# Layer-0 convolution hand-over sent in two parts ahead of the residual reload, and the last token tile finished by column halves

**Trace summary.** The page is one execution under the profiler, slowest core; times in us unless marked ns, Lnnn a source line. Parts: engine busy times, 40 slices in busy tenths (PEclk is TensorE's granted clock), DMA queues, the critical chain, the costliest instruction groups (busy, mean ns, idle before and its releaser), DMA issues.

```text
span 1998.7 us, 27744 instructions; the slowest of 8 cores (1968.8 to 1998.7 us)
## 1 busy us (share of the span) xinstructions
PE 1687.6 (84%) x10144; PEld 812.6 (41%) x10144; DVE 983.5 (49%) x1598; ACT 591.1 (30%) x831; POOL 83.8 (4%) x112
## 2 busy tenths in 40 slices
PE   1497863885799999999887988997789999999985
PEld 0134532532344444444344444443334444444442
DVE  1346671475453435444565556564634433453456
ACT  1335551473521010103333232423542111111132
POOL 1000010000000000000000000001000000000000
PEclk8689986887899999999998999999989999999997
DMA  9864598113432305422055753346240302240012
GB/s 169 144 188 72 82 170 204 53 42 126 64 43 49 53 12 85 64 43 43 13 115 109 120 155 85 106 98 160 101 85 1 64 1 32 41 78 10 1 65 105
DMA packets 106601, 162.37 MB, mean 81 GB/s; under 512 B 3264, under 2 KB 80832, under 8 KB 102210
## 3 DMA queue, kind: packets, MB, share of 16 engines
q0 software_dynamic: 79696, 104.48, 30.6%
q1 hardware_dynamic: 26772, 56.12, 8.9%
HBM read 214.07 MB, written 27.72 MB: 121 GB/s over the span
## 4 chain that ended last, share of the span: by engine, by line
PE 65%; DVE 11%; DMA 9%; ACT 8%; issue 6%; DVEq 0%; ACTq 0%; SPq 0%; POOLq 0%
PE PS L443 61%; PE PS L452 4%; DMA Wada<-w_ada 2%; DMA X<-xp 2%; ACT L464 1%; DMA scr_b<-BBR 1%; ACT HF L464 1%; DMA scr_z<-ZT 1%; DVE ST L1376 1%; DVE X L480 1%; DVE gTM L480 1%; DVE gRS L486 1%; DVE fRS L486 1%; ACT HB L464 1%; ACT H L464 1%
## 5 line engine op out<-in xcount | busy, mean ns | idle before, releaser
L443 PE MATMUL PS<-HF,Wg 128*128 128x512 bf16 x1408 | 342.6, 387 | 32.7 <-ACT HF L464 31.9
L443 PE MATMUL PS<-HF,Wu 128*128 128x512 bf16 x1408 | 334.9, 381 | 0.0
L443 PE MATMUL PS<-HID,Wd 128*128 128x512 bf16 x1408 | 314.9, 380 | 13.2 <-DVE HID L468 11.8
L468 DVE TENSOR_TENSOR HID<-SGT,PS 128x512 bf16<-128x512 f32 x176 | 120.7, 687 | 407.8 <-PE PS L443 375.6
L480 DVE SCALAR_TENSOR_TENSOR X<-PS,MOD,X 128x512 f32<-128x512 f32 x384 | 261.8, 744 | 104.1 <-PE PS L443 104.0
L464 ACT ACTIVATE SGT<-PS 128x512 f32<-128x512 f32 x176 | 104.9, 597 | 692.8 <-PE PS L443 632.3
L443 PEld LDWEIGHTS PS<-HF,Wg 128*128 128x128 bf16 x1408 | 138.8, 99 | 203.5 <-issue 46.4
L443 PEld LDWEIGHTS PS<-HID,Wd 128*128 128x128 bf16 x1408 | 136.2, 98 | 180.6 <-issue 20.9
L443 PEld LDWEIGHTS PS<-HF,Wu 128*128 128x128 bf16 x1408 | 138.4, 98 | 169.3 <-issue 5.9
L443 PE MATMUL PS<-HB,Wpw 128*128 128x512 bf16 x512 | 123.0, 401 | 36.2 <-DMA Wpw<-w_pw 22.6
L443 PE MATMUL PS<-Wv,H 128*128 128x512 bf16 x512 | 123.8, 385 | 19.1 <-DVE MOD L468 13.7
(11 more groups left out here) (181 smaller groups left out, 1438.9 us busy)
## 6 DMA issues: line engine op xcount, KB each, us to landing
Wada<-w_ada POOLq DMA_DIRECT2D x24, 1024.0 KB, 11.1
Wgu<-scr_wu POOLq DMA_DIRECT2D x12, 1024.0 KB, 5.3
Wgo<-scr_wo POOLq DMA_DIRECT2D x12, 1024.0 KB, 5.5
X<-xp SPq DMA_DIRECT2D x10, 1024.0 KB, 13.9
Wg<-w_gate POOLq DMA_DIRECT2D x10, 1024.0 KB, 11.1
Wu<-w_up POOLq DMA_DIRECT2D x10, 1024.0 KB, 12.5
Wd<-w_down POOLq DMA_DIRECT2D x10, 1024.0 KB, 9.7
yp<-X SPq DMA_DIRECT2D x16, 512.0 KB, 2.9
```

Of the source, the lines that this page charges most:

```text
L443: ins = pe.matmul(out, lhsT=l, rhs=r, start=(first and i == 0), stop=(last and i == n - 1))
L468: return S.comp('dve', lambda v, o=out, a=in0, b=in1, op=op: v.tensor_tensor(out=o, in0=a, in1=b, op=op), reads, writes)
```

**Starting point.**

| what (core 7) | value |
|---|---|
| spans of the 8 cores | 1968.8 to 1998.7 us |
| busy: PE, DVE, ACT | 1687.6, 983.5, 591.1 us (84%, 49%, 30%) |
| chain that ended last, by engine | PE 65%, DVE 11%, DMA 9%, ACT 8%, issue 6% |
| PE idle until BBC<-scr_b landed | 38.7 us, once |
| PE idle until ZR<-scr_z landed, at 285.3 us | 13.4 us, once |
| X<-xp, pieces of 1024 KB | x10, 13.9 us median from issue to landing |
| yp<-X, pieces of 512 KB | x16, 2.9 us median from issue to landing |

**Task.**

```python
for i in range(DEPTH):                       # DEPTH = 2
    sh1, sc1, g1, sh2, sc2, g2 = jnp.split(cs @ w_ada[i] + b_ada[i], 6, axis=-1)
    h = modulate(rmsnorm(x, norm_mix_g[i]), sh1, sc1)
    if i == 0:
        out = conv_module(h, ...)            # 1024->2048, GLU, depthwise conv of 31 rows,
                                             # layernorm, silu, 1024->1024
    else:
        out = gmlp_module(h, ...)
    x = x + g1[:, None, :] * out
    h = modulate(rmsnorm(x, norm_ffn_g[i]), sh2, sc2)
    x = x + g2[:, None, :] * (silu(h @ w_gate) * (h @ w_up)) @ w_down
return rmsnorm(x, final_norm_g)              # d_model 1024, d_ff 2816
```

**Change tried.** In the convolution phase `back` now makes one BBC tile for each group of four channel chunks. For both halves the first group is sent as soon as its four chunks are done, and a new `finish_half` sends the second group and only then reloads the residual, by tile and four chunks. For the first half it runs right after `ln0`, ahead of the first `c_gen(1)` steps; the release of the w_pw1 slots, on which FFN weights follow, stands after four of these steps. The copy cssc moves behind the second half. In layer 1 the last FFN unit of the last tile goes through `last_down`: the rest of tile 2's final task first, then the down projection, the statistics and the final norm by halves of 256 columns.

```diff
@@ ffn_tile
+        if release:
+            last_down(T, l, wd, bd, HID, B_HID, n)
+            return
         for m0 in (0, 4):
...
+    def last_down(T, l, wd, bd, HID, B_HID, n):
+        W = NT // 2
+        BG.finish('f%d' % (NTI - 2))
+        RSTD, B_RS = place("fRS", KBX(53.5), [128, 2, W], parts=2)
+        SQ, B_SQ = place("fSQ", KBX(57.5), [128, 2, KC, W], BF16, parts=4)
...
+        def down(h, m0):
+            banks = [ps_next() for _ in range(4)]
+            for mi in range(4):
+                m = m0 + mi
+                mm_group(PS[:, banks[mi], 0:W], [(wd[:, hc, m * 128:(m + 1) * 128], HID[:, hc, cols[h]]) for hc in range(n)],
+                         [bd, B_HID], [B_PS[banks[mi]]])
+                stt(T.xc[m][:, cols[h]], PS[:, banks[mi], 0:W], modcol(l, 5, m), T.xc[m][:, cols[h]], ALU.mult, ALU.add,
+                    [B_PS[banks[mi]], B_MOD[l][5], b_x[m][h]], [b_x[m][h]])
+            act(SQ[:, h, m0:m0 + 4, :], T.x3[:, m0:m0 + 4, cols[h]], AF.Square, [b_x[m][h] for m in range(m0, m0 + 4)],
+                [B_SQ[2 * h + m0 // 4]])
+
+        def stats(h):
+            b = ps_next()
+            mm_group(PS[:, b, 0:W], [(ONESB[:, :], SQ[:, h, c, :]) for c in range(KC)], [B_SQ[2 * h:2 * h + 2], B_ID],
+                     [B_PS[b]])
+            act(RSTD[:, h, :], PS[:, b, 0:W], AF.Sqrt, [B_PS[b]], [B_RS[h]], bias=EPS, scale=1.0 / D)
+            recip(RSTD[:, h, :], RSTD[:, h, :], [B_RS[h]], [B_RS[h]])
+
+        def out(h):
+            for c in range(KC):
+                stt(T.xc[c][:, cols[h]], T.xc[c][:, cols[h]], ppc('fng', c), RSTD[:, h, :], ALU.mult, ALU.mult,
+                    [b_x[c][h], B_PP, B_RS[h]], [b_x[c][h]])
+                if c % 2 == 1:
+                    S.dma('sp', yp_d[:, c - 1:c + 1, T.t0 + h * W:T.t0 + (h + 1) * W], T.x3[:, c - 1:c + 1, cols[h]],
+                          reads=[b_x[c - 1][h], b_x[c][h]])
+        down(0, 0)
+        down(0, 4)
+        down(1, 0)
+        stats(0)
+        down(1, 4)
+        out(0)
+        stats(1)
+        out(1)
@@ ln_gen
-                if h == 1 and c % 4 == 3:
-                    back(1, c // 4)
-                if c % 2 == 1:
-                    S.dma('sp', X[:, c - 1:c + 1, h * 1024:(h + 1) * 1024], xp_d[:, c - 1:c + 1, h * 1024:(h + 1) * 1024],
-                          writes=ta.xb[c - 1:c + 1] + tb.xb[c - 1:c + 1])
+                if c == 3:
+                    back(h, 0)
...
+        def finish_half(h):
+            back(h, 1)
+            for T in (pt[2 * h], pt[2 * h + 1]):
+                for c in (0, 4):
+                    S.dma('sp', X[:, c:c + 4, T.t0:T.t0 + NT], xp_d[:, c:c + 4, T.t0:T.t0 + NT], writes=T.xb[c:c + 4])
...
@@ conv_phase, after the last b_gen
         steps(b3, 1)
+        for _ in ln0:
+            pass
+        finish_half(0)
+        steps(c1, 4)
         for h in range(4):
             AR.release(('pw1', h))
-        back(0, 0)
-        for _ in ln0:
-            pass
-        back(0, 1)
+        steps(c1, 2)
         S.dma('sp', csp_d[:, :, :], ZL[:, :, :], reads=[B_ZL])
-        steps(c1, 6)
-        S.dma('sp', cssc_d[:, :, :], sc_d[:, 1:CTX, :])
...
@@ after ln1, between the first two FFN tiles
+        finish_half(1)
+        S.dma('sp', cssc_d[:, :, :], sc_d[:, 1:CTX, :])
...
```

More of the change, by code:

```diff
@@ L743, in ffn_tile @@
             tick()
-        if release:
+        if u == len(FUNITS) - 1 and T.idx == NTI - 1:
             AR.release(('g', l, u))
@@ L764, in ffn_tile @@
             mid(1)
+    def last_down(T, l, wd, bd, HID, B_HID, n):
[3 more added lines that the diff above has]
+        SQ, B_SQ = place("fSQ", KBX(57.5), [128, 2, KC, W], BF16, parts=4)
+        b_x = [[Buf("XT%d_%d" % (m, h)) for h in range(2)] for m in range(KC)]
+        for m in range(KC):
+            for h in range(2):
+                b_x[m][h].w = T.xb[m].w
+                b_x[m][h].r = list(T.xb[m].r)
+        cols = [slice(h * W, (h + 1) * W) for h in range(2)]
+        def down(h, m0):
[29 more added lines that the diff above has]
+        out(1)
     def ffn_sample(l, u, T, st, part):
@@ L813, in ffn_phase @@
                     last_tile(tiles[i])
+                if lastu and l == 1 and i == NTI - 1:
+                    pass
                 if u > 0 or i not in done:
@@ L816, in ffn_phase @@
                              mid=((lambda part, u=u: ffn_sample(l, u, samp, st, part)) if i == (2 if u == 0 and done else 1) else None),
-                             release=(lastu and i == NTI - 1))
+                             release=(lastu and l == 1 and i == NTI - 1))
                 it += 1
@@ L822, in ffn_phase @@
                 AR.release((k, l, u))
-        if last_tile is not None:
+        if last_tile is not None and l == 0:
             last_tile(tiles[-1])
@@ L1018, in back @@
             R_, B_R = BBR[h]
[L1019 to L1022, removed]
+            C_, b_ = place("BBC", KBX((0 if h == 0 else 28.5) + 8 * k), [128, 4, 4, 256], BF16)
+            BBC.setdefault(h, []).append((C_, b_))
             bd = BD[2 * h + k]
@@ L1026, in back @@
                   R_[:, :, 4 * k:4 * k + 4, :].rearrange("p b c s -> p b (c s)"), reads=[B_R[k]], writes=[b_bd])
-            S.dma('sp', C_[:, :, 4 * k:4 * k + 4, :].rearrange("p q c s -> p q (c s)"), bd, reads=[b_bd], writes=[B_C[k]])
+            S.dma('sp', C_.rearrange("p q c s -> p q (c s)"), bd, reads=[b_bd], writes=[b_])
         TTP = []
         def e_gen(T):
-            C_, B_C = BBC[T.idx // 2]
+            CB = BBC[T.idx // 2]
             TT2 = [place("TT", KBX(78.5 + 2 * i), [128, NT]) for i in range(2)] if T.idx % 2 == 0 else TTP[0]
@@ L1039, in e_gen @@
                 mm_group(PS[:, b, :].rearrange("p (q s) -> p q s", q=4),
-                         [(v[:, kc, o:o + 128], C_[:, :, kc, s0:s0 + 128]) for kc in range(KC)],
-                         [wb] + B_C, [B_PS[b]])
+                         [(v[:, kc, o:o + 128], CB[kc // 4][0][:, :, kc % 4, s0:s0 + 128]) for kc in range(KC)],
+                         [wb, CB[0][1], CB[1][1]], [B_PS[b]])
                 TT_, B_TT = TT2[m % 2]
@@ L1516, in build_program @@
     ffn_phase(1, last_tile=ffn1_last)
-    BG.finish('f%d' % (NTI - 1))
     S.final_wait('sp')
```

**Estimate beforehand.** TensorE was taken to stand still for a chain of transfers, the DMA engines 84% busy. BBC 24 us earlier less 3 us gives 21 net; 1997 - 21 - 2 is about 1974 us, range 1963 to 1985.

**Outcome.** The kernel now needs 1.2% less time.

The changed kernel took 1972.78 us (median of 4 runs, 1972.04 to 2085.33) against 1996.78 us before (1996.02 to 1998.49). The longest run was one in which one half of the chip ran at a lower clock; such runs are left out of every ratio in this document, though not out of the medians. The ratio, after to before, is 0.9877 with a 95% interval of 0.9858 to 0.9897: 24 us faster. The profiled execution took 1972.97 us and is shown on its slowest core, core 0, with a span of 1971.4 us; before it was core 7 with 1998.7 us.

What follows compares the result with a forecast made beforehand.

Steps and rivals of the forecast that it cites:

- BBC about 24 us earlier, because both order and bytes count: Convolution hand-over: with fewer bytes ahead and half of BBR sent early, BBC lands about 24 us earlier, 21 us net.
- One scr_b leaves the end of the chain, worth 13 to 15 us: Transfers before the BBC matmuls: sending BBR's first half before the second scr_z takes one scr_b off the tail, 13 to 15 us.
- The long scr_z shrinks from 25 to about 15 us: Second scr_z before BBC: the freed queue shortens it from 25 to about 15 us, though BBC's first part goes ahead.
- the way to a slower kernel: SyncE's queue stands on BBC's first part until scr_b lands; with scr_z still 25 us, about 2001 us; slower given 0.04.
- The first additions wait 3 us for the residual: Behind BBC: the residual now lands after it, so the first additions wait some 3 us, leaving 21 us net.
- The end gains 2 us: Kernel end: reciprocal (3.4 us) and eight outputs (5.4 us) halved in length, half overlapping the last down projections; 2 us gained.
- The second half's transfers give nothing: Convolution's second half: its transfers were not waited for before, so moving them was given no gain.
- Moving the slot release in the program does not hold the weight loads: Weight loads ahead of BBC: they stay there, because their queue waits only for the slots' readers.

**Why the prediction was right, and where its terms were off.**

The main cause of the gain is that the first half's 4 MB of residual no longer travel ahead of the convolution's last hand-over, for which TensorE stands still. With the residual put ahead again and all else as in the changed kernel, the stage from the last matmul of the first projection (`b_gen`) to the first matmul on BBC, the input of the second one, grew from 47.9 to 63.6 us (65.6 before the change; means of eight cores), and the time was 0.9982 of before instead of 0.9877. The copy cssc, which moved in the same change, was put back in no run. With the residual ahead it stayed moved, and there it and the early first part together made the stage only 2.0 us shorter than before.

The forecast was 1974 us; it took 1972.78. The mechanism was right, though the bytes ahead of BBC carried nearly all of the gain and the order of the transfers little. That the sum came so close is partly luck, for errors in its terms offset each other: BBC came less early than forecast, a cost of 3 us was not paid, and the end gave 1 us more. In the mean the cores' spans fell by 20.6 us, where the forecast was 23. Its terms:

- *BBC about 24 us earlier, because both order and bytes count.* It was 21.5 us earlier on the slowest core and 18.2 in the mean of all cores (348.8 to 330.6 us). The term was somewhat too large, and its split did not hold.
- *One scr_b leaves the end of the chain, worth 13 to 15 us.* This is the step that was mis-sized. With the first part sent late again and the residual behind, the stage was 50.9 us against 47.9: 3 us, where the same convolution phase differs by 1.4 us between two profiles, and the intervals of the two times overlap. The reason is in the chain of the changed kernel. SyncE issues in order, and its queue stands 19.3 us on the first scr_b so that BBC's first part may follow it; the second scr_z, which has been ready since about 289 us, is issued at 302.8 us. What the early part saves at the end it mostly takes away here.
- *The long scr_z shrinks from 25 to about 15 us.* It took 14.8 us, but began 13 us later and landed 2.6 us later than before. The forecast named this stall as the way to a slower kernel; half of it came about. What outweighed it came behind: with no residual piece between them and no cssc copy beside BBC, scr_b and BBC took 7.8 and 6.6 us, before 14.7 and 13.2 for the two scr_b and 9.3 for BBC.
- *The first additions wait 3 us for the residual.* They did, and it cost nothing. VectorE's timeline of the changed kernel shows what they waited for (the 27.04 us are all of its idle time, most of it the wait for BBC):

```profile
340.64 1.30 DVE L468 TENSOR_TENSOR X<-X,TT 128x512 f32<-128x512 f32 x2 [27.04 <-DMA X<-xp]
```

  The first addition starts 7.3 us after the first BBC matmul, before 4.6 us. TensorE went on meanwhile, for ScalarE takes the products out of PSUM (into TT) ahead of the additions: its first two such operations run at 336.8 and 338.5 us, before the first addition. The stage from the first BBC matmul to the first FFN matmul is 64.0 us against 64.1.
- *The end gains 2 us.* It gained 3.1 us in the mean (33.6 to 30.5), and with the old end put back it was 33.7 us again. The term was sized somewhat low.
- *The second half's transfers give nothing.* So it was: the stretch from the first FFN matmul to the last SGT, which holds them, took 1536.7 us before and 1537.4 after in the mean.
- *Moving the slot release in the program does not hold the weight loads.* True: they were issued at 273, 286, 287 and 295 us, before at 273, 286, 289 and 300. How much that left lying shows with the loads made to wait for BBC: the stage fell to 29.2 us and the ratio to 0.9820.

The Trainium skill says in "DMA: Bandwidth & Descriptors", section "Issuing engines are not separate DMA queues", that transfers started by different engines run on the same 16 DMA engines and interleave. The traces agree: a 1 MB scr_b issued by SyncE took 19.3 us while weights issued by GpSimd were in flight, and 7.5 us with those weights held back.

**What to carry to other kernels.**

Where an engine stands still for a chain of transfers while the DMA engines are busy throughout, look first at which bytes in flight nobody needs yet, and put them behind; the order of the needed ones came second here (15 us against 2 to 3). Sending a part early through a queue that issues in order delays all that stands behind its wait, so look for the transfer that becomes ready meanwhile. A line moved in the program holds back a load on another engine's queue only if that queue has a wait that says so; read it from the issue times.

**What had not been expected of the hardware.**

The share of busy DMA engines does not tell how much a wait can shrink. It was 0.84 in the stall before the change and 0.82 in the shorter stall after it; with four weight loads moved behind BBC as well, TensorE waited for 5.0 us, again with a share of 0.85.

A shorter stall did not spare the first matmuls behind it. In the stretches of the kernel with the weights held (columns as above), the granted clock falls to 0.56 in the six microseconds behind a 5 us wait, near the lower of its two levels, 1.2 of 2.4 GHz:

```profile
313.00:318.00 5.00, 0.20 (x1) 0.00 (x0) 0.93 (x2) 1.45 (x3) 0.00 (x0) 0.85 0.85 226
318.00:324.00 6.00, 5.81 (x16) 2.13 (x17) 0.00 (x0) 0.78 (x1) 2.50 (x3) 0.56 0.95 234
324.00:330.00 6.00, 6.00 (x38) 3.53 (x37) 3.48 (x6) 3.13 (x5) 0.00 (x0) 1.00 1.01 196
```

The timeline of TensorE in the same kernel shows the first 16 matmuls on BBC and the next 16 (start, busy us, line, operation, idle before):

```profile
318.19 6.12 PE L444 MATMUL PS<-BBC,Wpw 128*128 128x512 bf16 x16 [5.00 <-DMA BBC<-scr_b]
...
326.56 3.62 PE L444 MATMUL PS<-BBC,Wpw 128*128 128x512 bf16 x16
```

On the slowest cores shown here the first 16 took 6.27 us behind the wait of 38.7 us before the change, 5.06 behind the 21.1 us of the changed kernel, and 6.12 behind 5.0 us. In the mean of eight cores they took 5.6, 5.6 and 5.9 us behind waits of 35.7, 20.0 and 5.3 us, and the next 16 took 3.62 us each time. So each of these waits cost some 2 us beyond its length, and the shortest no less than the longest.
